# Hybrid decoder layer, one core: the first projection turns raw x in token halves, and the norm's roots are applied to finished column tiles

## The chip, the core and the metric

The kernel is one program on one core of a Trainium2 chip. The metric is the device time in microseconds (us) of one execution. Time before: 1110.12 us, the median of 3 runs (1107.87 to 1110.39).

## The reference

One decoder layer on 1024 tokens of width 1024, in float32. What the change touches is the first line and the users of `proj`:

```
hn = x * rsqrt(mean(x*x, per token) + eps) * mix_norm_w          # one root per token, one weight per channel
proj = hn @ w_in                                                 # 1024 x 2560: q | k | v | xr | gr, 512 columns each
A = differential attention (4 heads, causal, ALiBi) on q, k, v
R = RG-LRU(conv4(xr)) * gelu(gr)                                 # a scan over tokens, per channel
x = x + concat(A, R) @ w_out
x = x + mixture of experts(RMSNorm(x));  out = RMSNorm(x)
```

The root is a factor of each token (row), so it can be applied before the product with `w_in` or after it.

## The kernel before

A product in float32 accuracy is made of three matmuls: each operand is split into a high part (ACT copies it, rounded) and a low part (DVE subtracts the high part), and `split_products` (L62 to 74) issues high*high, high*low and low*high, at lines L69, L71 and L73. So every operand costs one ACT and one DVE pass.

Three blocks follow each other: "project" (`project_and_recur`), "attend" (`attend`), and "moe" (output projection, routing, 32 experts). Order within a block is the order in which each engine's function is written; semaphores join them.

**Head of the project block.** `x` comes as 8 tiles of 128 tokens x 1024 channels (`x_sb`), two in flight: SP issues tile n+2 when tile n is there (L204). Per tile: ACT squares and sums it (`square`, L268), takes the root (L270); DVE takes the reciprocal (L361) and multiplies the tile with root and norm weight in one pass (`scale`, L364); PE transposes its 8 blocks of 128x128 into PSUM (`turn`, L497, `ps_turn`); ACT writes the high part `hT_hi` (`high`, L275), DVE the low part `hT_lo` (`low`, L371). `hT` holds channels on partitions and tokens along the row. Two PSUM buffers alternate.

**Projections.** A "column tile" is 128 columns of `w_in`; `tile(n, c)` is 2 halves of 512 tokens x 8 channel blocks x 3 = 48 matmuls of 512 columns. `part(n, c, h, ks)` does one half of a tile for some channel blocks. The first two tiles' first halves (tokens 0 to 511) are laid between the last four turns; after the last low part PE turns the `rows` of channel constants (L517) and does the second halves. Then come tiles 3 to 10, with `gates(t)` (L538) after tiles 3, 5, 7 and 9. ACT moves each tile from PSUM to its home in SBUF (`evacuate`, L288) and splits the next weights (`split_high`, L283, writing into `k_parts`, whose low half DVE writes into `q_parts`, L377). DVE's `convolve(t)` (L387, L391) and `recur(t)` (L398 to L406), with ACT's `gates(t)` (L294 to L303), make the recurrent branch. After the last low part, DVE and ACT also make `soft`, a softplus of the channel constants (L419 to L440, ACT L315); ACT waits for it before it moves the first tile:

```
act.wait_ge(soft_ready, 1)
for tile in range(10):
    if 0 < tile < 9:
        split_high(...)          # waits for the PSUM tile whose weights it replaces
    ...
    evacuate(tile, home[tile], tile % 4)
```

GpSimd (POOL) only copies the gate weights (L246), and makes the ALiBi bias at the end (L249 to L255). Eight V tiles of 128 tokens close the block (L555 to L557).

**Attend.** While head h is worked on, PE projects the q and k of head h+1 into one PSUM bank, `ps_a`: 12 groups g of 512 tokens ("ahead"). ACT takes the high part at the end of a step (L700), DVE the low part at the start of the next (L728), and only then may PE write the bank again. In some steps (`SPLIT_AT`) ACT and DVE also split the next ahead weights (L705, L753).

Of the kernel before, what the change touches and what calls it, by code (L numbers as in the profile page):

```python
# [5 lines left out]
P = 128  # L6
# [15 lines left out]
CT = 4  # L22
# [55 lines left out]
FIRST_AT = 2  # L78

# [23 lines left out]
def project_and_recur(nc, io, persist):  # L103
# [5 lines left out]
    with ExitStack() as ctx:  # L109
# [25 lines left out]
        stat = sb("stat", [P, 3, TT])  # L135
        eps = sb("eps", [P, 1])
        ps = [ctx.enter_context(nc.psum_tensor(f"ps_proj{n}", [P, 2, HALF], F32)) for n in range(2)]
        ps_t = [ctx.enter_context(nc.psum_tensor(f"ps_turn{n}", [P, 2, HALF], F32)) for n in range(2)]
        junk, xn_sb, norm_w = tmp[0:2], tmp[2:4], tmp[4]
        x_sb = lambda n: qkvT[:, span(n, 1)].rearrange("p o n -> p (o n)")  # L140
# [7 lines left out]
        norm_w_in = sem("norm_w_in")  # L148
        gates_in = sem("gates_in")
        x_in = [sem(f"x_in{n}") for n in range(2)]  # L150
        w_in = [sem(f"w_in{n}") for n in range(2)]
        consts = sem("consts")
# [7 lines left out]
        xn_ready = sem("xn_ready")  # L160
# [31 lines left out]
        def _(sp):  # L192
            for c in range(2):
                sp.dma_start(x_sb(c), io["x"][0][c * P:(c + 1) * P, :]).then_inc(x_in[c], 16)
# [5 lines left out]
            for i in range(1, TT // 2):  # L200
                for c in range(2):

                    sp.wait_ge(x_in[c], i * 16)
                    sp.dma_start(x_sb(i * 2 + c), io["x"][0][bass.ds(i * (2 * P) + c * P, P), :]).then_inc(x_in[c], 16)  # L204
                if i == 1:
                    load(3 * HALF, 1, 0)
# [17 lines left out]
            sp.dma_start(ahead_raw, w_cols[:, :, ahead_cols(0)]).then_inc(raw_here, 16)  # L224
            sp.wait_ge(low_here, 1)
# [3 lines left out]
        def _(pool):  # L229
# [29 lines left out]
        def _(act):  # L259
            link = Link(act, act_own)  # L260
            act.dma_start(norm_w[:, :], io["mix_norm_w"][0].partition_broadcast(P)).then_inc(norm_w_in, 16)
# [4 lines left out]
            def square(i, c):  # L266
# [1898 lines left out]
```

## Time and profile before

| | us |
|---|---|
| median of 3 runs (lowest, highest) | 1110.12 (1107.87, 1110.39) |
| the profiled execution: its time | 1109.41 |
| its span in the trace | 1107.7 |
| project block, 0 to about 205 | PE busy 188 |
| attend block, 205 to 365 | PE busy 148 |
| output projection, routing, experts, 365 to the end | PE busy 721 |

The span is the time from the first to the last instruction in the trace; 1.7 us of the execution lie outside it. In the page, each digit is the busy share of a fortieth of the span; "released by" in a timeline row (`<-`) names what ended an engine's idle time; `x8` means eight instructions merged in one row.

### The profile page before, as it was taken

Reading aid. Unit: us, or ns where it says so; the run is one execution under the profiler, and the core shown is the slowest. Engines: PE = TensorE matmul, PEld = TensorE weight load, DVE = VectorE, ACT = ScalarE, POOL = GpSimd, SP = SyncE. Lnnn points to the kernel's source line nnn. Section 1 sums busy time; section 2 is a strip of 40 time slices with the busy share of each in tenths; the row PEclk is TensorE's granted clock in tenths of the full one; section 3 lists DMA queues with packets and bytes.
Section 4 is the critical chain, followed back from the end, with each engine's and each line's share of the span. In section 5 each row is a group of like instructions: output and inputs, shape, how many; then the busy total and the mean of one; then the engine's idle time right before and its main releaser. Section 6 shows DMA issues by size and latency. Waiting matters only on the chain.

```text
span 1107.7 us, 15658 instructions
## 1 busy us (share of the span) xinstructions
PE 1058.1 (96%) x5257; PEld 863.7 (78%) x5257; DVE 854.5 (77%) x1212; ACT 730.8 (66%) x988; POOL 137.1 (12%) x158
## 2 busy tenths in 40 slices
PE   4999999999998799999999999999999999999994
PEld 3877777777786688878888888888888888888871
DVE  6375564136657777668999999999999999999996
ACT  6355573246558622236788888888888887888863
POOL 1000010000000100002251111212111121211010
PEclk9999999999999899999999999999999999999997
DMA  7111200000012643477989999999999999999797
GB/s 258 41 39 53 69 12 12 27 20 20 22 53 102 231 151 138 153 266 319 395 335 423 395 391 381 378 392 373 386 379 392 379 384 381 382 387 376 292 376 309
DMA packets 62955, 273.35 MB, mean 247 GB/s; under 512 B 13152, under 2 KB 27648, under 8 KB 42432
## 3 DMA queue, kind: packets, MB, share of 16 engines
q1 hardware_dynamic: 53424, 255.20, 60.0%
q0 software_dynamic: 9344, 17.06, 4.2%
q8 instruction: 26, 0.43, 0.1%
q10 hardware_dynamic: 144, 0.52, 0.1%
q14 instruction: 17, 0.14, 0.0%
HBM read 255.97 MB, written 33.55 MB: 261 GB/s over the span
## 4 chain that ended last, share of the span: by engine, by line
PE 61%; DVE 4%; DMA 1%; ACT 1%; issue 0%; SPq 0%; DVEq 0%; POOLq 0%; ACTq 0%
PE ps_moe L69 18%; PE ps_moe L71 18%; PE ps_moe L73 18%; PE ps_moe L1527 2%; PE ps_moe L1572 1%; PE ps_moe L1310 1%; DVE w_lo L1492 1%; DVE wout_lo L1094 1%; DVE qkvT L2034 1%; PE ps_moe L1300 1%; PE ps_moe L2014 0%; DMA y_second<-y_d 0%; DMA y_d<-y_sb,entries 0%; PE ps_moe L1323 0%; PE ps_moe L1293 0%
## 5 line engine op out<-in xcount | busy, mean ns | idle before, releaser
L1492 DVE TENSOR_TENSOR w_lo<-qkvT,w_hi 128x1024 fp32r<-128x1024 f32 x192 | 223.9, 1225 | 3.0 <-ACT w_hi L1488 0.6
L1488 ACT ACTIVATE w_hi<-qkvT 128x1024 fp32r<-128x1024 f32 x192 | 192.5, 1056 | 13.3 <-PE ps_moe L73 13.3
L69 PE MATMUL ps_moe<-w_hi,x_hi 128*128 128x512 f32 x520 | 163.6, 396 | 1.2 <-DVE x_lo L1545 1.1
L71 PE MATMUL ps_moe<-w_lo,x_hi 128*128 128x512 f32 x520 | 160.9, 391 | 0.0
L73 PE MATMUL ps_moe<-w_hi,x_lo 128*128 128x512 f32 x520 | 160.4, 390 | 0.0
L1492 DVE TENSOR_TENSOR w_lo<-gate_up,w_hi 128x1024 fp32r<-128x1024 f32 x128 | 148.2, 1226 | 2.1 <-ACT w_hi L1488 0.4
L1488 ACT ACTIVATE w_hi<-gate_up 128x1024 fp32r<-128x1024 f32 x128 | 126.5, 1056 | 4.9 <-PE ps_moe L73 4.9
L73 PEld LDWEIGHTS ps_moe<-w_hi,x_lo 128*128 128x128 f32 x520 | 97.6, 188 | 21.1
L71 PEld LDWEIGHTS ps_moe<-w_lo,x_hi 128*128 128x128 f32 x520 | 97.6, 188 | 21.0
L69 PEld LDWEIGHTS ps_moe<-w_hi,x_hi 128*128 128x128 f32 x520 | 95.1, 188 | 19.5 <-DVE x_lo L1545 1.3
L69 PE MATMUL ps_moe<-w_hi,h_hi 128*128 128x512 f32 x248 | 79.5, 401 | 0.0
L71 PE MATMUL ps_moe<-w_lo,h_hi 128*128 128x512 f32 x248 | 76.7, 390 | 0.0
L73 PE MATMUL ps_moe<-w_hi,h_lo 128*128 128x512 f32 x248 | 76.7, 390 | 0.0
L1492 DVE TENSOR_TENSOR w_lo<-down,w_hi 128x1024 fp32r<-128x1024 f32 x64 | 75.8, 1223 | 0.8 <-ACT w_hi L1488 0.3
L1488 ACT ACTIVATE w_hi<-down 128x1024 fp32r<-128x1024 f32 x64 | 65.9, 1057 | 7.2 <-PE ps_moe L73 7.2
L1557 DVE TENSOR_TENSOR x_lo<-ps_moe,x_hi 128x1024 fp32r<-128x1024 f32 x31 | 38.0, 1225 | 29.0 <-ACT x_hi L1553 29.0
L69 PE MATMUL ps_proj<-hT_hi,k_parts 128*128 128x512 f32 x160 | 55.0, 409 | 1.6 <-DVE hT_lo L371 1.6
L1553 ACT ACTIVATE x_hi<-ps_moe 128x1024 fp32r<-128x1024 f32 x31 | 31.8, 1025 | 36.3 <-PE ps_moe L1527 36.3
L71 PEld LDWEIGHTS ps_moe<-w_lo,h_hi 128*128 128x128 f32 x248 | 46.6, 188 | 10.2
L73 PEld LDWEIGHTS ps_moe<-w_hi,h_lo 128*128 128x128 f32 x248 | 46.5, 188 | 10.0
L1028 ACT ACTIVATE qkvT<-x_sb 128x1024 f32<-128x1024 f32 x8 | 8.5, 1060 | 69.4 <-DVE x_sb L1102 69.4
L73 PE MATMUL ps_proj<-hT_hi,q_parts 128*128 128x512 f32 x160 | 52.9, 395 | 0.0
(288 smaller groups left out, 1989.2 us busy)
## 6 DMA issues: line engine op xcount, KB each, us to landing
qkvT<-in_w_exp_gate SPq DMA_DIRECT2D x32, 1024.0 KB, 8.7
qkvT<-in_w_exp_up SPq DMA_DIRECT2D x32, 1024.0 KB, 16.0
gate_up<-in_w_exp_gate SPq DMA_DIRECT2D x32, 1024.0 KB, 8.9
gate_up<-in_w_exp_up SPq DMA_DIRECT2D x32, 1024.0 KB, 15.8
qkvT<-in_w_exp_down SPq DMA_DIRECT2D x16, 2048.0 KB, 15.9
down<-in_w_exp_down SPq DMA_DIRECT2D x16, 2048.0 KB, 15.7
hn_d<-qkvT SPq DMA_DIRECT2D x16, 512.0 KB, 3.7
w_raw<-in_w_in SPq DMA_DIRECT2D x6, 1024.0 KB, 5.8
```

The costliest lines, as they stand in the source:

```text
L69: nc_mm(o, lh, rh[h], start=start, stop=False)
L71: nc_mm(o, lh, rl[h], start=False, stop=False)
L73: last = nc_mm(o, ll, rh[h], start=False, stop=stop)
L1094: dve.tensor_tensor(wout_lo[:, k], wout_raw[:, k], wout_hi[:, k].bitcast(F32), ALU.subtract).then_inc(wout_split, 1)
L1300: mm = pe.transpose(ps_h[:, k // 4, (k % 4) * P:(k % 4 + 1) * P], x2_sb[:, n % 2, k * P:(k + 1) * P], ident[:, :])
L1310: mm = pe.matmul(ps_r[:, AT_LOGITS:AT_LOGITS + NG + NE], x2T[:, n % 2, k], w_rt[:, k], start=k == 0, stop=k == KT - 1)
L1488: act.activation(two(w_hi, r), raw_unit(u, par), ACT.Copy).then_inc(q.split_high, 1)
L1492: dve.tensor_tensor(two(w_lo, r), raw_unit(u, par), two(w_hi, r).bitcast(F32), ALU.subtract).then_inc(q.split_low, 1)
L1527: mm = pe.transpose(ps_t[:, k // 4, (k % 4) * P:(k % 4 + 1) * P], x_sb[:, par, k * P:(k + 1) * P], ident[:, :])
L1553: act.activation(x_hi[:, par], turned_rows(ps_t[:, :, :]), ACT.Copy).then_inc(q.x_high, 1)
L1557: dve.tensor_tensor(x_lo[:, par], turned_rows(ps_t[:, :, :]), x_hi[:, par].bitcast(F32), ALU.subtract).then_inc(q.x_ready, 1)
L1572: mm = pe.transpose(ps_t[:, 0, f * P:(f + 1) * P], h_sb[:, f * P:(f + 1) * P], ident[:, :])
```

## The change

- **x loads:** all 8 tiles are asked for at once, each with its own semaphore; the first weight tile is loaded as two halves, behind x tiles 0 and 3.
- **Turning:** PE transposes x as it comes. A turn is now one channel block of 4 token tiles (4 transposes into one bank of 512 columns, 4 banks in rotation), 8 for each token half. The norm weight is turned into a column (`norm_col`) and multiplied in by the same ACT and DVE passes that make the high and low parts; `scale` is gone.
- **Order on PE:** `part` is issued one channel block at a time between turns; the first tile's second half ends with the last turns, and the channel constants are turned after it.
- **Roots:** ACT squares tiles as it has time; one root and one reciprocal for all 8 tiles after the last low part. SP writes the 1024 roots to DRAM (`root_d`), waits, and reads them back broadcast to all partitions (`root_rows`). POOL multiplies each of the 10 column tiles in its home by `root_rows`; convolution, gelu and the q/k splits wait for that (`rooted`). The V tiles get the root as the scale of their evacuation. SP's later weight loads stand behind the two root transfers.
- **Attend:** a second broadcast keeps the roots; for each ahead group DVE multiplies PSUM by the roots into SBUF (which frees the bank), ACT copies the high part, POOL subtracts for the low part. ACT's copy moves to the start of the next step, behind the weight split.

The lines taken away from `square`, `high`, `scale`, `low` and `turn`, and their old calls, stand in the kernel above; a line of "..." marks what is left out.

```diff
-        stat = sb("stat", [P, 3, TT])
+        stat, root_rows = persist["token_stat"], qkvT[:, 1]
...
         def _(sp):
-            for c in range(2):
-                sp.dma_start(x_sb(c), io["x"][0][c * P:(c + 1) * P, :]).then_inc(x_in[c], 16)
...
+            for n in range(TT):
+                sp.dma_start(x_sb(n), io["x"][0][n * P:(n + 1) * P, :]).then_inc(x_in[n], 16)
+                if n in (0, 3):
+                    c = n // 3
+                    sp.dma_start(w_raw[:, 0, :, c * P:(c + 1) * P],
+                                 w_cols[:, :, 3 * HALF + c * P:3 * HALF + (c + 1) * P]).then_inc([w_first, w_in[0]][c], 16)
+            load(4 * HALF, 2, 1)
...
-            load(4 * HALF, 2, 1)
...
+            sp.wait_ge(root_ready, 1)
+            sp.dma_start(persist["root_d"].rearrange("(t p) -> p t", p=P), stat[:, 2, :], allow_slow_non_contiguous=True).then_inc(root_out, 16)
+            sp.wait_ge(root_out, 16)
+            sp.dma_start(root_rows, persist["root_d"].partition_broadcast(P)).then_inc(root_in, 16)
             for c in range(2):
                 load((3 + c) * HALF + 2 * P, c + 3, c)
...
+            sp.wait_ge(lru_done, CT + 1)
+            sp.dma_start(persist["root_rows"][:, :], persist["root_d"].partition_broadcast(P)).then_inc(persist["roots_kept"], 16)
...
-            with pool.Fori(0, CT) as t:
+            pool.wait_ge(root_in, 16)
+            for tile in range(10):
+                pool.wait_ge(proj_out, tile + 3)
+                pool.tensor_tensor(home[tile], home[tile], root_rows, ALU.mult).then_inc(rooted, 1)
+                t = tile - 1
+                if not 0 <= t < CT:
+                    continue
...
                 pool.wait_ge(gates_done, t + 1)
-                pool.tensor_copy(gate_cur[:, :, :], gate_w[:, bass.ds(t, 1)].rearrange("p o g j -> p (o g) j")).then_inc(cur_ready, 1)
+                pool.tensor_copy(gate_cur[:, :, :], gate_w[:, t]).then_inc(cur_ready, 1)
...
+            def square(n):
+                act.wait_ge(x_in[n], 16)
+                link(act.activation(junk[n % 2][:, :], x_sb(n), ACT.Square, accum_out=stat[:, 0, n:n + 1]))
+            def high(half, k):
+                act.wait_ge(turned, half * KT + k + 1)
+                act.activation(hT_hi[:, k, half * HALF:(half + 1) * HALF], turn_banks[k % 4], ACT.Copy,
+                               scale=norm_col[:, k:k + 1]).then_inc(hi_out, 1)
...
-                act.wait_ge(proj_out, gate_tile[t] + 3)
+                act.wait_ge(rooted, gate_tile[t] + 1)
...
+            square(0)
+            act.wait_ge(w_first, 16)
+            act.activation(w_hi[:, 0], w_raw[:, 0, :, 0:P], ACT.Copy).then_inc(w_hi_ready, 1)
+            square(1)
+            square(2)
+            act.wait_ge(norm_ready, 1)
+            for half in range(2):
+                for k in range(KT):
+                    if half == 0 and k == 4:
+                        act.wait_ge(w_in[0], 16)
+                        act.activation(w_hi[:, 1], w_raw[:, 0, :, P:2 * P], ACT.Copy).then_inc(w_hi_ready, 1)
+                    high(half, k)
+                if half == 0:
+                    for n in range(3, 6):
+                        square(n)
+            for n in range(6, TT):
+                square(n)
+            link(act.activation(stat[:, 1, :], stat[:, 0, :], ACT.Sqrt, bias=eps[:, 0:1], scale=1.0 / D))
+            act.sem_inc(squares_done, 1)
             act.wait_ge(chan_ready, 2)
             act.activation(soft[:, 2, :], soft[:, 1, :], ACT.Exp, scale=-1.0).then_inc(exp_ready, 1)
             act.wait_ge(soft_ready, 1)
...
-                act.activation(v_nat[:, j], ps[j % 2][:, (j // 2) % 2], ACT.Copy).then_inc(proj_out, 1)
+                act.activation(v_nat[:, j], ps[j % 2][:, (j // 2) % 2], ACT.Copy, scale=stat[:, 2, j:j + 1]).then_inc(proj_out, 1)
...
+            def low(half, k):
+                dve.wait_ge(hi_out, half * KT + k + 1)
+                at = slice(half * HALF, (half + 1) * HALF)
+                dve.scalar_tensor_tensor(out=hT_lo[:, k, at], in0=turn_banks[k % 4], scalar=norm_col[:, k:k + 1],
+                                         in1=hT_hi[:, k, at].bitcast(F32), op0=ALU.mult, op1=ALU.subtract).then_inc(lo_out, 1)
...
-                dve.wait_ge(proj_out, x_tile[t] + 3)
+                dve.wait_ge(rooted, x_tile[t] + 1)
...
+            dve.wait_ge(norm_turned, 1)
+            dve.tensor_copy(norm_col[:, :], turn_banks[3][:, 0:KT]).then_inc(norm_ready, 1)
+            dve.wait_ge(norm_ready, 1)
+            split_low(1, 0)
+            for half in range(2):
+                for k in range(KT):
+                    if half == 0 and k == 4:
+                        split_low(2, 1)
+                    low(half, k)
+            dve.wait_ge(squares_done, 1)
+            dve.reciprocal(stat[:, 2, :], stat[:, 1, :]).then_inc(root_ready, 1)
...
+            def turn(half, k):
+                pe.wait_ge(lo_out, half * KT + k + 1)
+                for n in range(4):
+                    if k == 0:
+                        pe.wait_ge(x_in[half * 4 + n], 16)
+                    last = pe.transpose(turn_banks[k % 4][:, n * P:(n + 1) * P],
+                                        x_sb(half * 4 + n)[:, k * P:(k + 1) * P], ident[:, :])
                 last.then_inc(turned, 1)
             def part(n, c, h, ks):
                 for k in ks:
+                    pe.wait_ge(lo_out, 4 + h * KT + k + 1)
                     last = split_products(pe, [ps[c % 2][:, h, :]], w_hi[:, c % 2, k, :], w_lo[:, c % 2, k, :],
                                           [hT_hi[:, k, h * HALF:(h + 1) * HALF]],
                                           [hT_lo[:, k, h * HALF:(h + 1) * HALF]], k == 0, k == KT - 1)
                 return last
...
+            pe.wait_ge(norm_in, 16)
+            pe.transpose(turn_banks[3][:, 0:KT], norm_rows, ident[0:KT, 0:KT]).then_inc(norm_turned, 1)
+            pe.wait_ge(norm_ready, 1)
+            for k in range(4):
+                turn(0, k)
+            pe.wait_ge(w_lo_ready, 1)
+            for k in range(KT):
+                part(1, 0, 0, [k])
+                if k < 4:
+                    turn(0, k + 4)
+            pe.wait_ge(w_lo_ready, 2)
+            for k in range(KT):
+                part(2, 1, 0, [k])
+                if k > 3:
+                    turn(1, k - 4)
+            for k in range(KT):
+                if k < 4:
+                    turn(1, k + 4)
+                last = part(1, 0, 1, [k])
+            last.then_inc(proj_done, 1)
+            pe.wait_ge(lo_out, 4 + 2 * KT)
...
-            for c in range(2):
-                part(c + 1, c, 1, range(KT)).then_inc(proj_done, 1)
+            part(2, 1, 1, range(KT)).then_inc(proj_done, 1)
...
+            def low(g):
+                pool.wait_ge(ahead_high, g + 1)
+                pool.tensor_tensor(ahead_home(g, 1), ahead_full(g), ahead_home(g, 0).bitcast(F32), ALU.subtract).then_inc(ahead_out, 1)
             for h in range(1, HEADS):
+                for g in range(4 * h - 8 if h > 1 else 0, 4 * h - 4):
...
+                if (g := LAST_AT.get(step - 1)) is not None:
+                    act.wait_ge(ahead_read, g + 1)
+                    need(act, scores_done, g // 4 * TT)
+                    act.activation(ahead_home(g, 0), ahead_full(g), ACT.Copy).then_inc(ahead_high, 1)
...
-                if (g := LAST_AT.get(step)) is not None:
-                    act.wait_ge(ahead_done, g + 1)
-                    need(act, scores_done, g // 4 * TT)
-                    act.activation(ahead_home(g, 0), ps_a[:, :], ACT.Copy).then_inc(ahead_high, 1)
...
-                    dve.wait_ge(ahead_high, g + 1)
-                    dve.tensor_tensor(ahead_home(g, 1), ps_a[:, :], ahead_home(g, 0).bitcast(F32),
-                                      ALU.subtract).then_inc(ahead_out, 1)
+                    tokens = slice(g % 2 * HALF, (g % 2 + 1) * HALF)
+                    if g == 0:
+                        dve.wait_ge(persist["roots_kept"], 16)
+                    dve.wait_ge(ahead_done, g + 1)
+                    need(dve, ahead_out, g - 1)
+                    dve.tensor_tensor(ahead_full(g), ps_a[:, :], root_rows[:, tokens], ALU.mult).then_inc(ahead_read, 1)
...
-                    need(pe, ahead_out, g)
+                    need(pe, ahead_read, g)
```

How the order changes at three places. First PE, from its first instruction (`ps_turn` is the transposes' PSUM, `ps_proj` the products'). Before:

```order
L497 MATMUL ps_turn<-ident,scratch_51 128x128 x40
L69 MATMUL ps_proj<-hT_hi,k_parts 128x512
L71 MATMUL ps_proj<-hT_lo,k_parts 128x512
L73 MATMUL ps_proj<-hT_hi,q_parts 128x512
L69 MATMUL ps_proj<-hT_hi,k_parts 128x512
```

Now:

```order
L530 MATMUL ps_turn<-ident,tmp 128x8
L517 MATMUL ps_turn<-ident,qkvT 128x128 x16
L69 MATMUL ps_proj<-hT_hi,k_parts 128x512
L71 MATMUL ps_proj<-hT_lo,k_parts 128x512
L73 MATMUL ps_proj<-hT_hi,q_parts 128x512
L517 MATMUL ps_turn<-ident,qkvT 128x128 x4
L69 MATMUL ps_proj<-hT_hi,k_parts 128x512
```

The first product stood behind 40 transposes of 5 token tiles and now stands behind 16, of 4 token tiles. Second ACT, where the turning ends and the tiles' evacuation begins. Before:

```order
L275 ACTIVATE hT_hi<-ps_turn 128x8x128 x3
L315 ACT_TABLE_LOAD
L315 ACTIVATE soft<-soft 128x4
L288 ACTIVATE mixT<-ps_proj 128x1024
L283 ACTIVATE k_parts<-w_raw 128x1024
```

Now:

```order
L290 ACTIVATE hT_hi<-ps_turn,norm_col 128x512 x8
L286 ACTIVATE scratch_51,token_stat<-qkvT 128x1024 x2
L338 ACTIVATE token_stat<-token_stat,eps 128x8
L341 ACT_TABLE_LOAD
L341 ACTIVATE soft<-soft 128x4
L303 ACTIVATE mixT<-ps_proj 128x1024
L298 ACTIVATE k_parts<-w_raw 128x1024
```

Two squares and the common root have come in ahead of the table load. Third POOL, in the project block, behind its gate weight loads. Before, a loop of the copy at L246 stood alone; now:

```order
L258 TENSOR_TENSOR mixT<-mixT,qkvT 128x1024 x2
L264 COPY gate_cur<-gate_w 128x256
L258 TENSOR_TENSOR mixT<-mixT,qkvT 128x1024
L264 COPY gate_cur<-gate_w 128x256
L258 TENSOR_TENSOR mixT<-mixT,qkvT 128x1024
L264 COPY gate_cur<-gate_w 128x256
```

Two root products stand ahead of the first copy of gate weights, and each later copy alternates with a product.

## Rows read from the trace of the kernel before

**Rows 1.** The page, part 1: busy time of each engine

```profile
PE 1058.1 (96%) x5257; PEld 863.7 (78%) x5257; DVE 854.5 (77%) x1212; ACT 730.8 (66%) x988; POOL 137.1 (12%) x158
```

**Rows 2.** Waits of PE, 0 to 60 us: total, times, longest

```profile
PE ps_turn L497 <- DVE scratch L364: 9.1, 1, 9.1
PE ps_turn L497 <- DVE hT_lo L371: 5.1, 3, 2.3
```

**Rows 3.** Stretches: length, busy of PE, PEld, DVE, ACT, POOL; clock, DMA, GB/s

```profile
3.00:6.00 3.00, 0.00 (x0) 0.00 (x0) 0.00 (x0) 0.12 (x1) 2.44 (x4) 1.00 0.99 392
9.00:25.20 16.20, 9.46 (x40) 7.98 (x40) 12.73 (x16) 12.44 (x22) 0.85 (x1) 1.00 0.84 273
...
365.00:1107.70 742.70, 721.52 (x3480) 595.16 (x3480) 658.77 (x862) 526.49 (x601) 120.26 (x127) 0.99 0.88 341
```

**Rows 4.** Timeline of PE in the head: start, length, instruction

```profile
14.78 1.94 PE L497 MATMUL ps_turn<-ident,scratch 128*128 128x128 f32 x8 [2.08 <-DVE hT_lo L371]
...
25.22 0.79 PE L69 MATMUL ps_proj<-hT_hi,k_parts 128*128 128x512 f32 x1 [1.63 <-DVE hT_lo L371]
...
29.65 0.63 PE L71 MATMUL ps_proj<-hT_lo,k_parts 128*128 128x512 f32 x1
...
30.07 0.63 PE L73 MATMUL ps_proj<-hT_hi,q_parts 128*128 128x512 f32 x1
...
34.35 1.04 PE L497 MATMUL ps_turn<-ident,scratch 128*128 128x128 f32 x8
...
35.14 0.47 PE L69 MATMUL ps_proj<-hT_hi,k_parts 128*128 128x512 f32 x1
...
52.96 0.61 PE L69 MATMUL ps_proj<-hT_hi,k_parts 128*128 128x512 f32 x2
```

**Rows 5.** Timeline of SP's queue: the first x issues, and the next ones

```profile
0.78 0.86 SPq L194 DMA_DIRECT2D qkvT<-in_x  x2
...
5.81 1.87 SPq L204 DMA_DIRECT2D qkvT<-in_x  x2
```

**Rows 6.** Groups by shape, 0 to 365 us: busy, mean ns, idle before

```profile
L700 ACT ACTIVATE q_parts<-ps_a 128x512 fp32r<-128x512 f32 x6 | 3.6, 598 | 10.7 <-PE ps_a L73 10.7
L747 DVE SCALAR_TENSOR_TENSOR prob<-prob,coef 128x512 f32<-128x512 f32 x4 | 3.0, 753 | 0.1
```

**Rows 7.** Timeline from the turned channel constants to the third tile's weights

```profile
41.73 0.24 PE L517 MATMUL ps_turn<-ident,rows 32*128 32x32 f32 x1
...
46.07 0.17 DVE L440 TENSOR_SCALAR soft<-soft 128x4 f32<-128x4 f32 x1
...
48.70 1.05 ACT L283 ACTIVATE k_parts<-w_raw 128x1024 fp32r<-128x1024 f32 x1
...
49.78 1.23 DVE L377 TENSOR_TENSOR q_parts<-w_raw,k_parts 128x1024 fp32r<-128x1024 f32 x1 [3.54 <-ACT k_parts L283]
```

**Rows 8.** DMA issues, 363 to 385 us: KB each, median us to landing

```profile
norm_t<-in_ffn_norm_w SPq DMA_DIRECT2D x1, 4.0 KB, 2.8
...
ffn_w<-in_ffn_norm_w SPq DMA_DIRECT2D x1, 512.0 KB, 4.6
```

**Rows 9.** Timeline of POOL, and of DVE beside it

```profile
163.49 1.90 POOL L255 TENSOR_SCALAR bias<-bias 128x1024 f32<-128x1024 f32 x1
203.62 1.04 POOL L669 TENSOR_SCALAR bias_odd<-bias 128x1024 f32<-128x1024 f32 x1 [38.24 <-POOLq L109]
...
162.41 2.06 DVE L456 TENSOR_TENSOR k_parts<-qkvT,k_parts 128x1024 fp32r<-128x1024 f32 x1
```

**Rows 10.** Timeline: the first tile's convolution (DVE) and the first gates (PE)

```profile
57.82 3.92 DVE L391 SCALAR_TENSOR_TENSOR scratch<-mixT,chan,scratch 128x1023 f32<-128x1023 f32 x3
...
63.84 3.59 PE L538 MATMUL ps_turn<-scratch,gate_cur 128*128 128x512 f32 x8
```

**Rows 11.** Waits of PE, 205 to 320 us (all of them)

```profile
PE ps_a L69 <- DVE q_parts L728: 1.8, 2, 0.9
PE ps_a L69 <- DVE k_parts L728: 0.8, 1, 0.8
```

**Rows 12.** Timeline: DVE takes the weight split ahead of the ahead group

```profile
211.68 1.23 DVE L753 TENSOR_TENSOR ahead_w<-qkvT,ahead_w 128x1024 fp32r<-128x1024 f32 x1 [20.16 <-ACT ahead_w L705]
212.82 0.68 DVE L728 TENSOR_TENSOR q_parts<-ps_a,q_parts 128x512 fp32r<-128x512 f32 x1
```

More of the change, by code:

```diff
@@ L78 @@
 FIRST_AT = 2
+ROOT_AT = 225216
 def ahead_cols(f):
@@ L147, in project_and_recur @@
         rows_in = sem("rows_in")
-        norm_w_in = sem("norm_w_in")
+        norm_in = sem("norm_in")
         gates_in = sem("gates_in")
-        x_in = [sem(f"x_in{n}") for n in range(2)]
+        x_in = [sem(f"x_in{n}") for n in range(TT)]
         w_in = [sem(f"w_in{n}") for n in range(2)]
+        w_first = sem("w_first")
         consts = sem("consts")
@@ L406, in recur @@
                 dve.tensor_tensor(mixT[:, t], mixT[:, t], r_sb[:, :], ALU.mult).then_inc(lru_done, 1)
-            scale(0, 0)
-            scale(0, 1)
-            for n in range(TT):
-                if n + 2 < TT:
-                    scale((n + 2) // 2, n % 2)
-                low(n // 2, n % 2)
-                if n in (2, 4):
-                    split_low(n // 2, n // 2 - 1)
+            dve.wait_ge(norm_turned, 1)
[9 more added lines that the diff above has]
+            dve.reciprocal(stat[:, 2, :], stat[:, 1, :]).then_inc(root_ready, 1)
             dve.wait_ge(chan_t, 1)
@@ L486, in _ @@
         def _(pe):
-            for free, n in ((turned, 2), (lo_out, 2), (proj_done, 2), (proj_out, 2), (gates_done, 1), (gates_read, 1)):
+            for free, n in ((lo_out, 4), (proj_done, 2), (proj_out, 2), (gates_done, 1), (gates_read, 1)):
                 pe.sem_inc(free, n)
             pe.wait_ge(consts, 1)
-            def turn(i, c):
-                pe.wait_ge(xn_ready, i * 2 + (c + 1))
-                pe.wait_ge(lo_out, i * 2 + (c + 1))
-                for k in range(KT):
-                    last = pe.transpose(ps_t[c][:, k // 4, (k % 4) * P:(k % 4 + 1) * P],
-                                        xn_sb[c][:, k * P:(k + 1) * P], ident[:, :])
+            def turn(half, k):
[5 more added lines that the diff above has]
+                                        x_sb(half * 4 + n)[:, k * P:(k + 1) * P], ident[:, :])
                 last.then_inc(turned, 1)
@@ L506, in part @@
                 return last
-            for n in range(TT):
-                turn(n // 2, n % 2)
-                if n > 3:
-                    pe.wait_ge(lo_out, TT // 2 + 2)
-                    pe.wait_ge(w_lo_ready, n // 2 - 1)
-                    part(n // 2 - 1, n // 2 - 2, 0, range(4 * (n % 2), 4 * (n % 2) + 4))
-            pe.wait_ge(lo_out, TT + 2)
+            pe.wait_ge(norm_in, 16)
[19 more added lines that the diff above has]
+            pe.wait_ge(lo_out, 4 + 2 * KT)
             pe.wait_ge(rows_in, 80)
@@ L598, in attend @@
         ahead_done = sem("ahead_done")
+        ahead_read = sem("ahead_read")
         ahead_high = sem("ahead_high")
@@ L670, in _ @@
                                    ALU.mult, ALU.mult).then_inc(bias_ready, 1)
+            for g in range(AHEAD - 4, AHEAD):
+                low(g)
         @block.scalar
@@ L2089, in build @@
         persist["prob"] = nc.alloc_sbuf_tensor_at("prob", [P, 3, 2, SEQ], F32, offset=nc.sbuf_base - 12 * SEQ * 4)
+        persist["root_rows"] = nc.alloc_sbuf_tensor_at("root_rows", [P, SEQ], F32, offset=ROOT_AT)
+        persist["root_d"] = nc.dram_tensor("root_d", (SEQ,), F32).ap()
         persist["ahead_raw"] = qkvT[:, 7].rearrange("p (k n) -> p k n", n=P)
-        for name in ("raw_here", "high_here", "low_here"):
+        for name in ("roots_kept", "raw_here", "high_here", "low_here"):
             persist[name] = ctx.enter_context(nc.semaphore(name))
```

65 lines of the change are left out of this document (19 added, 46 removed).

## Prediction, made before the changed kernel was run

> **What bounds the kernel now.** I read the page first: PE is busy 96% of the span [rows 1], so the question is where PE is idle or slow, not how busy ACT and DVE are. The stretches show where: to the end PE is busy 721.5 of 742.7 us [rows 3], in a part that the change leaves alone, while from 9 to 25.2 us it is busy only 9.5 of 16.2, and before 9 us not at all. PE's waits then name the causes: 9.1 us for DVE's first `scale`, which waits for x, square, root and reciprocal, and 5.1 us in three waits for `low` [rows 2]. The timeline shows the third cost. Matmuls of 512 columns start 0.42 us apart at 29.65 and 30.07, and eight transposes take 1.94 us at 14.78; from 30.5 matmuls start 0.23 apart and eight transposes cost 35.14 - 34.35 = 0.79, with the switch about 0.9 [rows 4]. 512 columns in 0.42 us is the 1.2 GHz level, in 0.23 the 2.4 GHz level, though the clock column reads 1.00 in the head [rows 3]. PE had worked without a pause since 25.22 when it rose, 5.3 us. Tile 3, the first full column tile, starts at 52.96 [rows 4]. All behind it is a chain of PE work with little idle time, so what the head gives reaches the end, unless a later wait eats it.
>
> **The head, step by step.** I call P the end of the first tile's second half.
> *x.* Before, tiles 2 and 3 were asked for only when tiles 0 and 1 had come, at 5.81 [rows 5]. Now the first 4 x tiles and one weight half, 5 x 512 KB, with about 0.3 MB of gate weights, move back to back: 2.9 MB at the 392 GB/s of the stretch from 3 to 6 us [rows 3] is 7.4 us. Three transfers of 512 KB (1.57 MB, 4.0 us at that rate) brought the first tile at 5.81, so the flow began at about 1.8. That gives 9.2; 1.3 for the last receipt and the weights' 512-byte runs makes 10.5 (ends 9.5 and 12.5). The first turn's last transpose ends 0.25 later, 10.75.
> *PE.* Behind it, to P, stand 15 turns of 4 transposes, at 0.48 us (half of 0.79 and the switch) 7.2 us, and 24 triples of matmuls at 0.68, 16.4 us: 23.6 at full clock. The first 5.3 us run at half speed and give 2.65, so P = 10.75 + 5.3 + 20.9 = 37.0.
> *Does ACT or DVE hold it up?* One turn and one triple take PE 1.16 us; ACT's high part of 512 columns takes 0.6 and DVE's three-operand pass 0.75 [rows 6], so both keep up. The three squares between the halves (1.25 each) stand beside 6 us of PE work. Removed `scale` (8 of 1.3 us) frees DVE. This part I cost at nothing; if that cover fails, 0.4 us for each of 8 turns.
> *The softplus chain comes out of hiding.* Before, the channel constants were turned at 41.73, `soft` was done at 46.24, and the first tile only at 47.4, so ACT waited for PE. Now the constants are turned at P, when the first tile is done already, and ACT may not move it before `soft` is ready. By the old rows, from the turn of the constants: first evacuation, then the third tile's weight split by ACT (48.70 in the old order, now about 47.2), DVE's half 1.23, together 7.9 us [rows 7]. Two squares, the root and the table load in front of ACT's exponential add 0.4. PE has only 0.3 + 5.5 us of work (the second tile's second half). It stalls 2.5 us, and tile 3 starts at P + 8.3 = 45.3 instead of 52.96: **-7.7**.
>
> **The roots.** The trace shows no product on POOL and no write of single elements, so both are bounded.
> *Round trip.* 1024 elements of 4 bytes took 2.8 us from issue to landing as a load, and a broadcast of 512 KB 4.6 [rows 8]. With 0.7 for root, reciprocal and issue, `root_rows` lands at P + 8.1. Low end P + 7; the high end is open, since the rows show only a load. The Trainium skill (DMA: Bandwidth & Descriptors, Specifications) says that transfers below 512 B do a read-modify-write; no row here shows a store of such runs, and by the load's row it costs nothing more.
> *Product.* A one-input pass of 1024 on POOL took 1.04 us alone and 1.90 beside DVE [rows 9]. One input alone, 1.04, is the low end, twice the disturbed pass, 3.8, the high one; I take 2.1, two undisturbed passes. By the Trainium skill (GPSIMD Engine Reference, Elementwise — side-by-side cycle accounting) a two-input pass of 2048 takes 4497 ns, so an estimate of 2.25; the sum would be the same.
> *Collision.* DVE's two-input pass took 2.06 instead of 1.23 while POOL read [rows 9]. The Trainium skill (SBUF — State Buffer, Who interferes with whom) says that such a pair excludes each other; the rows agree, and it speaks against 22 products on POOL. So each product may hold DVE up by its length. Who waits: the tightest place is the first gates. Products of tiles 0 and 1 end at P + 12.3; DVE's split for tile 4 ends by P + 11.4, then the convolution, 0.8 + 3.9 and its start 0.6 [rows 10], ends between P + 17 and P + 18.5. PE wants it at P + 8.3 + 10.9 = P + 19.2 (52.96 to 63.84 before, [rows 4, 10]). I take **+0.5**. Later convolutions wait for products that stand behind POOL's copies, which wait for gates; they come up to 4 us later but had about 17 us before the gates. The q and k tiles come 2 to 3 us later, with some 3 us in hand before their first scores. SP's weight loads behind the round trip come by P + 10, wanted at P + 19. All these cost nothing while those margins stand.
>
> **Attend.** PE waits 2.6 us for `ps_a`, three times 0.9, in the steps with a weight split [rows 11]: DVE took the split at 211.68 first, for which ACT had been late behind its own copy, and then the low part [rows 12]. Now the split no longer stands behind the bank's end, and one DVE pass of 0.7 frees the bank: -2.6. Twelve POOL differences of about 1.1 beside DVE may take some back, between 0 and 2.6: +0.6. Sum **-2.0**.
>
> **Sum.** -7.7 + 0.5 - 2.0 = -9.2 against the profiled execution: 1109.41 - 9.2 = 1100.2. The median of the runs is 0.7 above that execution, so I give 1100.9.
>
> **Rivals.**
> 1. *The forecast*, 0.60: 1097.5 to 1104.5. The ends are x at 9.5 or 12.5, the clock 1.5 earlier or later (0.8 us), attend at -3 or 0.
> 2. *POOL is late*, 0.14: products of 3.8 us put the first convolution behind by 3.4 and the margin of 1 is gone; +2.5 there and attend's gain lost: 1104 to 1107. For it: the undisturbed 1.04 grows to 1.90 [rows 9]. Against: DVE is idle for long parts of each tile.
> 3. *More comes back*, 0.12: the clock is up after the first turns and the stall stays at 1 us: 1095 to 1097.5.
> 4. *The loads don't come faster*, so the change doesn't do what it says, 0.07: a queue of ten transfers serves each no sooner, and the fourth tile lands at 17 (at the 273 GB/s of [rows 3] with its pauses): 6.5 us of the head's gain are lost, 1106.5 to 1109.
> 5. *The roots come too late*, 0.07, the slower side: one mechanism, the store of 1024 single elements. Every us beyond a landing at P + 9 is a us of PE waiting at the first gates. From 10 us more than the load's 2.8 it eats the whole gain; at 16 us more the kernel takes 1116.
> The Trainium skill's read-modify-write (above) would be such a cause; it gives no time.
>
> **How the numbers follow.** A measurement of this kernel tells about 0.3%, 3.3 us, from no change; that puts the bounds at 1106.8 and 1113.4. Rivals 1 to 3 end below the first: faster 0.87. Rival 4 gives 0.07 of no change, mostly at its edge; rival 5 counts as slower, 0.06, and 0.01 of it as no change. For 8 in 10 the range takes the forecast, all of rival 2 and most of 3: 1096 to 1107.
>
> **What would show it.** Right: the fourth x tile in by 10 to 12 us; PE without a wait from there to P near 37; a wait of PE for DVE's split of about 2.5 us ahead of the third tile, which starts near 45; the first gates within 11 us behind it, plus 0.5; no wait for `ps_a`; POOL's products at 2 to 2.5 us. Wrong: a head in which turns wait for `low`; root transfers of more than 12 us together; a convolution that starts later than P + 14; or an expert stage of another length than 742.7 us to the end, since the head's gain only counts if that stage keeps its time.

## The result, and the profile after

The changed kernel takes 1114.88 us (median of 10 runs, 1112.19 to 1118.93); the kernel before takes 1110.26 beside it (10 runs). The ratio is 1.0049, 95% interval 1.0037 to 1.0062: slower, where the forecast was 1100.9 and faster. The profiled execution has a span of 1110.8 us against 1107.7, 3.1 of the 4.6 us between the medians. (The spans of the other nine runs of the changed kernel lie between 1110.4 and 1117.2, so the profile shows one of the short ones; experiment 8 has the trace of a longer execution.)

The engines' sums hardly differ from [rows 1], except GpSimd's:

```profile
PE 1056.0 (95%) x5258; PEld 861.1 (78%) x5258; DVE 862.8 (78%) x1206; ACT 733.0 (66%) x989; POOL 179.0 (16%) x180
```

So the question is again where PE waits. All its waits of the first 300 us in the kernel after (`<-` and what it waited for: total, times, longest); they answer to [rows 2] and [rows 11]:

```profile
PE ps_turn L517 <- DMA qkvT<-in_x: 8.1, 4, 3.3
PE ps_turn L572 <- DVEq L409: 5.7, 1, 5.7
PE ps_proj L588 <- ACT qkvT L303: 3.3, 1, 3.3
PE ps_turn L530 <- DMA tmp<-in_mix_norm_w: 3.3, 1, 3.3
PE ps_proj L69 <- DVE q_parts L393: 2.3, 1, 2.3
PE ps_t L853 <- DVEq L768: 1.2, 1, 1.2
```

The waits for `scale` and `low` are gone, and so are those for `ps_a`. Three are new behind the head: 2.3 us at tile 3 (forecast), 5.7 us at the first gates (L572 waits for the end of the first convolution), and 3.3 us at the second V tile (L588 waits for the evacuation of tile 10).

The first new wait costs more than its length. PE in the kernel after, by stretches (length, busy of PE, PEld, DVE, ACT, POOL; granted clock as a share of 2.4 GHz, DMA share, GB/s):

```profile
42.00:45.00 3.00, 2.04 (x9) 1.34 (x8) 0.83 (x5) 1.98 (x3) 0.00 (x0) 1.00 0.00 0
45.00:48.00 3.00, 1.70 (x6) 1.43 (x7) 2.34 (x2) 1.85 (x2) 0.00 (x0) 0.89 0.00 0
48.00:51.00 3.00, 3.00 (x9) 2.29 (x9) 0.11 (x1) 0.00 (x0) 0.00 (x0) 0.55 0.43 97
51.00:54.00 3.00, 3.00 (x15) 2.47 (x14) 0.00 (x0) 0.00 (x0) 0.56 (x1) 1.00 0.99 273
60.00:63.00 3.00, 0.00 (x0) 0.00 (x0) 2.93 (x3) 2.39 (x3) 2.76 (x1) 1.00 0.01 3
63.00:66.00 3.00, 1.23 (x2) 0.72 (x3) 2.85 (x3) 0.00 (x0) 0.58 (x1) 0.73 0.02 5
66.00:69.00 3.00, 3.00 (x6) 1.24 (x6) 2.93 (x4) 0.00 (x0) 0.00 (x0) 0.70 0.00 0
```

PE paused from 44.0 to 46.3; just behind it the granted clock reads 0.55, nearly the 1.2 GHz level, and 9 matmuls fit in 3 us where 15 did. After the pause of 5.7 us it reads 0.73 and 0.70. Tile 3 takes 12.7 us (46.3 to 59.0) instead of 10.9, and the eight matmuls of the first gates 5.2 instead of 3.6 [rows 10], 1.6 more.

Why the first convolution is late, in order of time (start, length, instruction; idle before). First SP's queue in the kernel after:

```profile
38.30 0.38 SPq L222 DMA_DIRECT2D root_d<-token_stat  x1
48.71 0.33 SPq L224 DMA_DIRECT2D qkvT<-root_d  x1
```

POOL, which waits for the broadcast:

```profile
53.44 4.74 POOL L258 TENSOR_TENSOR mixT<-mixT,qkvT 128x1024 f32<-128x1024 f32 x2 [47.99 <-DMA qkvT<-root_d]
58.13 0.86 POOL L264 COPY gate_cur<-gate_w 128x256 f32<-128x256 f32 x1
60.24 3.34 POOL L258 TENSOR_TENSOR mixT<-mixT,qkvT 128x1024 f32<-128x1024 f32 x1 [1.25 <-ACT mixT L303]
```

DVE, which waits for POOL's first product:

```profile
55.86 2.86 DVE L403 TENSOR_SCALAR scratch<-mixT,chan 128x1024 f32<-128x1024 f32 x1 [7.75 <-POOL mixT L258]
58.76 5.89 DVE L407 SCALAR_TENSOR_TENSOR scratch<-mixT,chan,scratch 128x1023 f32<-128x1023 f32 x3
```

The store of the roots was issued at 38.30; the broadcast, which waits for it, went out at 48.71: 10.4 us for 4 KB. The broadcast landed at 53.4 and POOL's first product ended at 55.8. DVE's convolution takes 3.92 us for its three long passes [rows 10] and 0.81 for the first one when nothing disturbs it. Here it took 8.8, because its first pass waited out the second product and one of the next the third. It ended at 64.65; PE had wanted it at 59.0.

The third wait, 100 us later, is also made of a product that comes late and of collisions. DVE in the kernel after:

```profile
123.24 2.87 DVE L403 TENSOR_SCALAR qkvT<-mixT,chan 128x1024 f32<-128x1024 f32 x1 [3.03 <-POOL mixT L258]
...
137.48 3.24 DVE L422 TENSOR_TENSOR mixT<-mixT,scratch 128x1024 f32<-128x1024 f32 x1
140.64 1.21 DVE L393 TENSOR_TENSOR q_parts<-w_raw,k_parts 128x1024 fp32r<-128x1024 f32 x1
```

ACT, which splits the V weights and then works up to the evacuation of tile 10:

```profile
142.19 1.02 ACT L303 ACTIVATE qkvT<-ps_proj 128x1024 f32<-128x1024 f32 x1 [4.17 <-PE ps_proj L73]
147.27 3.91 ACT L351 ACTIVATE wv_hi<-w_raw 128x1024 fp32r<-128x1024 f32 x4 [4.05 <-DMA w_raw<-in_w_in]
...
164.15 1.01 ACT L303 ACTIVATE qkvT<-ps_proj 128x1024 f32<-128x1024 f32 x1
```

The last convolution waited 3.03 us for its product, then its first pass waited out the next one (2.87 for 0.81). DVE's last pass of the recurrence behind it met POOL's eighth product (137.16 to 139.64) and took 3.24 instead of 1.22. Behind it stands the weight split of tile 10, whose end frees the buffer for the V weights. It ended at 141.85, where the kernel before had it at 133.33: 8.5 us later, with PE only 2.5 later there (V tiles from 156.32, before from 153.78). ACT waited 4.05 us for the load of the V weights, then went through copies and the last gates before it came to the evacuation that PE wanted (164.15). Before, that evacuation ended at 158.45 and PE began the second V tile at 159.22, so the margin was 0.8 us. DVE's split and ACT's evacuation in the kernel before:

```profile
132.11 1.22 DVE L377 TENSOR_TENSOR q_parts<-w_raw,k_parts 128x1024 fp32r<-128x1024 f32 x1
...
157.44 1.01 ACT L288 ACTIVATE qkvT<-ps_proj 128x1024 f32<-128x1024 f32 x1
159.42 0.60 ACT L331 ACTIVATE qkvT<-ps_proj 128x512 f32<-128x512 f32 x1 [0.97 <-PE ps_proj L557]
```

Milestones, profiled executions (us): the first sigmoid of the first gates, the odd bias at the start of attend, the first load of the router's weights at the start of the last block, the end of the span.

| kernel | first sigmoid | attend | router's load | end | from attend to end |
|---|---|---|---|---|---|
| before | 67.5 | 203.6 | 363.4 | 1107.7 | 904.1 |
| after | 70.0 | 209.9 | 366.4 | 1110.8 | 900.9 |
| difference | +2.5 | +6.3 | +3.0 | +3.1 | -3.2 |

The attend block itself is 3.3 us shorter, and the stretch behind it as long as before (744.3 and 744.4).

### The profile page after: what moved, and what is told of

It reads as the page before. It is cut to its first block, busy times and chain, and to the rows that moved or that the text cites. A ratio compares the mean times of both kernels' runs of the same rounds, so it can differ in the third digit from the quotient of the medians.

```text
span 1110.8 us, 15665 instructions
## 1 busy us (share of the span) xinstructions
PE 1056.0 (95%) x5258; PEld 861.1 (78%) x5258; DVE 862.8 (78%) x1206; ACT 733.0 (66%) x989; POOL 179.0 (16%) x180
## 4 chain that ended last, share of the span: by engine, by line
PE 61%; DVE 4%; DMA 1%; ACT 1%; issue 0%; SPq 0%; DVEq 0%; POOLq 0%; ACTq 0%
PE ps_moe L69 18%; PE ps_moe L71 18%; PE ps_moe L73 18%; PE ps_moe L1576 2%; PE ps_moe L1621 1%; PE ps_moe L1359 1%; DVE w_lo L1541 1%; DVE wout_lo L1143 1%; DVE qkvT L2083 1%; PE ps_moe L1349 1%; DMA y_d<-y_sb,entries 1%; PE ps_moe L2063 0%; DMA y_second<-y_d 0%; PE ps_moe L1372 0%; PE ps_moe L1342 0%
## 5 line engine op out<-in xcount | busy, mean ns | idle before, releaser
L1537 ACT ACTIVATE w_hi<-down 128x1024 fp32r<-128x1024 f32 x64 | 65.9, 1057 | 7.2 <-PE ps_moe L73 7.2
L1555 POOL COPY y_entry<-entries 128x1 int32 x28 | 34.8, 1242 | 122.4 <-ACT y_sb L1634 122.4
```

The source lines that it names most:

```text
L1537: act.activation(two(w_hi, r), raw_unit(u, par), ACT.Copy).then_inc(q.split_high, 1)
L1555: pool.tensor_copy(copy[:, par:par + 1], entries[:, span(chunk, 1)]).then_inc(ready, 1)
```

## The experiments

In the texts VectorE is DVE, ScalarE is ACT, TensorE is PE and GpSimd is POOL of the rows. Ratios are to the kernel before, with the 95% interval in brackets.

**1. The roots turned and stored in rows.** TensorE turns the eight columns of roots, and the store moves 8 runs of 512 B instead of 1024 single elements.

```
-dma_start(root_d.rearrange("(t p) -> p t", p=P), stat[:, 2, :])
+pe.transpose(ps_t[1][0:TT, 0, 0:P], stat[:, 2, :], ident)
+dve.tensor_copy(rows[0:TT, :], ps_t[1][0:TT, 0, 0:P])
+dma_start(root_d.rearrange("(t p) -> t p", p=P), rows[0:TT, :])
```

> Theory A (the loss is made by the late roots: the store of 1024 single elements takes 10.4 us, so GpSimd's first product starts at 53.4): with the roots turned on TensorE and stored as 8 rows of 512 B the store takes about 3 us, the broadcast lands near 46, the first convolution is done before tile 3 ends at 59, the wait of 5.7 us at the first gates and the 1.6 us of half clock behind it go, while the wait of 3.3 us at the first V tile stays: about 1107.5 us, ratio to before 0.997 to 0.998. Theory B (GpSimd's products cost too much and stop VectorE, whenever the roots come): first convolution still slow, a wait of 2 us or more is left at the first gates, and the ratio stays above 1.001.

Measured: 1105.23 us, ratio 0.9967 (0.9953 to 0.998). SP's queue:

```profile
39.01 0.29 SPq L224 DMA_DIRECT2D root_d<-rows  x1
40.24 0.33 SPq L226 DMA_DIRECT2D qkvT<-root_d  x1
```

1.2 us instead of 10.4. The first product starts at 44.7; the wait at the first gates is gone; that of 3.3 us at the V tile stays, as theory A says. The products still disturb VectorE (2.64 for 0.81), now inside the margin. The gain is larger than either theory stated. This one edit turns the change from slower to faster: 9.65 us between the medians, 7.8 between the two profiled spans.

**2. The products on VectorE, the roots as late as in the change.**

```
-pool.tensor_tensor(home[tile], home[tile], root_rows, ALU.mult)
+dve.tensor_tensor(home[tile], home[tile], root_rows, ALU.mult)   # ahead of convolve(t), recur(t)
```

> All ten products on VectorE, the roots as late as in the changed kernel (53.4). Theory B: product 1.2 us and a convolution of 4.7 us undisturbed, done at 59.4 where it was 64.6: the wait at the first gates falls from 5.7 to about 0.6 us, and the V weights are split in time again (the wait of 3.3 us at the first V tile falls under 1): 1106 to 1108 us, ratio 0.996 to 0.998. Theory A with only the roots to blame: the wait at the first gates stays over 3 us and the ratio over 1.001. Rival to both: ten products of 1.2 us make VectorE late later on, and PE waits in the stretch from 70 to 150 us.

Measured: 1103.62 us, ratio 0.9949 (0.9934 to 0.9963). DVE at the first convolution:

```profile
53.04 1.23 DVE L395 TENSOR_TENSOR mixT<-mixT,qkvT 128x1024 f32<-128x1024 f32 x1 [5.04 <-DMA qkvT<-root_d]
54.42 0.81 DVE L403 TENSOR_SCALAR scratch<-mixT,chan 128x1024 f32<-128x1024 f32 x1 [0.15 <-DVE mixT L395]
55.27 3.92 DVE L407 SCALAR_TENSOR_TENSOR scratch<-mixT,chan,scratch 128x1023 f32<-128x1023 f32 x3
```

Done at 59.2, with the roots at 53.0. PE waits 0.3 us at the first gates and not at all at the V tile. So the late roots alone cost 0.3 us, and the products alone nothing at that place (experiment 1): the wait of 5.7 us needs both, and either cure removes it. Neither theory was right alone, and both kernels came out faster than either had it. VectorE's 12 us more of work cost nothing that PE waits for. The V wait, which stayed in experiment 1 and is gone here, comes from the products on GpSimd.

**3. The constants worked out in the head,** between the eighth turned block and the second half.

```
+if k == 4: pe.transpose(ps[1][:, 1, 0:32], rows, ident[0:32, 0:32])   # was behind the first tile
+if half == 0: constants()                                              # the softplus chain on VectorE
```

> The chain of small operations on the gates' constants is moved into the head, before the eighth column block, so that nothing of it stands behind the first tile. Theory C (the stall of 2.3 us and the half clock behind it are what the gain was lost to): tile 3 starts at 43.9 instead of 46.3 at full clock, 4 us come back, about 1111 us, ratio 1.000 to 1.001. Theory A or B: tile 3 starts as early, but the first gates wait for roots and products as before, until 64.6: the wait there grows from 5.7 to about 10 us, and the time stays within 1 us of the changed kernel's, ratio 1.003 to 1.005.

Measured: 1117.69 us, ratio 1.0074 (1.0059 to 1.0088), slower than the change by 2.8 us, outside the range of either theory. PE has no pause at tile 3, and waits 9.8 us at the first gates. During that pause the clock falls to its lower level altogether (the columns as above):

```profile
57.00:60.00 3.00, 0.31 (x2) 0.00 (x0) 1.70 (x1) 1.95 (x2) 3.00 (x2) 1.00 1.07 361
60.00:63.00 3.00, 0.00 (x0) 0.00 (x0) 2.93 (x3) 1.42 (x2) 3.00 (x3) 0.52 0.34 107
63.00:66.00 3.00, 0.00 (x0) 0.00 (x0) 2.96 (x2) 0.00 (x0) 1.65 (x1) 0.50 0.00 0
66.00:69.00 3.00, 1.84 (x2) 0.84 (x3) 2.85 (x3) 0.00 (x0) 0.00 (x0) 0.50 0.00 0
69.00:72.00 3.00, 3.00 (x8) 1.40 (x6) 2.89 (x4) 0.00 (x0) 0.00 (x0) 0.77 0.00 0
```

What I had missed: the constants made the head longer (PE waited 1.0 us for their rows, and ScalarE loaded two tables ahead of the roots), so the roots were stored at 41.1 instead of 38.3. The first gates began 2.4 us later (67.2 instead of 64.8), and the span is 2.4 longer. The end of the convolution sets the time at the first gates, and what PE does earlier ahead of it is worth nothing. This is rival 5's rule, each us of the roots about a us of PE, seen at a second point.

**4. The kernel before, with all of x asked for at once.**

```
-sp.wait_ge(x_in[c], i * 16)
+x_in = [sem(f"x_in{n}") for n in range(TT)]     # eight loads, no waits between them
```

> The kernel before with all eight loads of x asked for at once and nothing else changed. ScalarE waited 1.7, 0.2 and 1.9 us for x between the tiles of the head. If these waits set the head's pace, tile 3 starts 2 to 3.5 us sooner than at 52.96 and the ratio is 0.997 to 0.998 (and the turning of raw x is worth only the other 4 us of the 6.7 gained there). If the chain square, root, scale, turn, split of one token tile sets it, under 1 us comes back and the ratio is 0.999 to 1.000.

Measured: 1109.40 us, ratio 0.9991 (0.9982 to 1.0000). The constants are turned at 40.2 instead of 41.7 and the first sigmoid comes at 65.9 instead of 67.5: 1.6 us, between the two cases, and 0.8 between the medians, whose interval reaches 1. So of the 6.7 us by which tile 3 starts earlier in the change, the loads make some 1.6; the rest, by subtraction, is left to turning raw x by token halves.

**5. Roots in rows, GpSimd's eighth product held** until VectorE has split the last weights.

```
+if tile == 7: pool.wait_ge(w_lo_ready, 10)
```

> The kernel with the roots stored in rows (1105.2 us), and GpSimd's product of the eighth tile held until VectorE has split the weights of the tenth. Theory: the wait of 3.3 us at the first V tile comes from that product alone, which lies before VectorE's last product of a recurrence (137.5, 3.2 us where it took 1.2) and so delays the split behind it, the release of the buffer, the load and the copy of the V weights by 2 us, while the slack of before was under 1. Then the wait falls by about 2 us to 1.3 or less and the time to about 1103, ratio 0.994 to 0.995. If the V weights are late for another reason (VectorE behind since the first convolutions), the wait stays at 3 and the ratio at 0.997.

Measured: 1104.61 us, ratio 0.9953 (0.9939 to 0.9966). DVE's pass takes 1.23 again (L426), and PE's wait at the V tile falls to 1.2:

```profile
130.60 1.23 DVE L426 TENSOR_TENSOR mixT<-mixT,scratch 128x1024 f32<-128x1024 f32 x1
131.74 1.22 DVE L397 TENSOR_TENSOR q_parts<-w_raw,k_parts 128x1024 fp32r<-128x1024 f32 x1
```

2.1 of the 3.3 us are this one collision's. The last convolution still waits 3.02 us for its product and is then held up (2.87 for 0.81); that this makes the other 1.2 us was not tested by itself. The time fell by less: against experiment 1 the ratio moves by 0.0014 and the intervals overlap. In the two traces the stretch from the first sigmoid to attend is 2.0 us shorter (137.9, 139.9), but here x's fourth tile came 0.7 us later and the sigmoid 1.2. The wait is shown, its 2 us in the time are not.

**6. Roots in rows, constants before the first turn,** their rows asked for by ScalarE's queue.

```
-sp.dma_start(rows[at:at + n, :], flat)
+act.dma_start(rows[at:at + n, :], flat)          # at the start
+constants(); split_low(1, 0)                     # before the first turn
```

> Roots stored in rows, and the rows of the gates' constants asked for by ScalarE's queue at the start, turned and worked out before the first turn, while TensorE waits for x. If the stall of 2.2 us behind the first tiles and the half clock behind it (0.75 and 0.68 in the two slices from 45 to 51) are one loss, both go: tile 3 starts at 43.5 and ends near 54.5 where it ended near 58; the first convolution then has about 1 us less than it needs. About 3 to 4 us less than with the rows alone (1105.2): 1101.5, ratio 0.9925 to 0.994. If the clock falls anyway (the stretch before is what it answers to), 2 us: ratio 0.9945 to 0.9955. If the constants' chain makes the head late, nothing: 0.9965.

Measured: 1104.99 us, ratio 0.9957 (0.9943 to 0.9971), in time as the weakest of the three cases, in ratio just outside the middle one. The pause at tile 3 and the low clock behind it are gone (1.00 from 39 to 60 us), but the first tile ends at 39.3, not 37.4 as in experiment 1. Of this, 0.8 us is x, whose fourth tile came later. The rest is clock: matmuls stand 0.24 apart only from 18.9 on, in experiment 1 from 16.0 on. The first sigmoid comes 1.2 us earlier. That was lost again at the V tile, where the same pause of 3.2 us now pulled the clock down (experiment 1: 1.00 throughout). PE by stretches in this kernel (length, busy of PE; clock, DMA share, GB/s):

```profile
153.00:156.00 3.00, 0.19 (x1) 0.91 0.00 0
156.00:159.00 3.00, 3.00 (x8) 0.52 0.00 0
159.00:162.00 3.00, 3.00 (x15) 1.00 0.37 150
```

**7. All three: roots in rows, constants first, products on VectorE.** The edits are those above.

> Roots stored in rows, constants first, and all ten products on VectorE. From the kernel with VectorE's products and late roots (1103.6) the stall of 2.3 and the half clock of 1.8 us go, and nothing is lost elsewhere: about 1099.5 us, ratio 0.990 to 0.992. Rival: once TensorE runs through, VectorE with 12 us more of work is late for a gate or a weight split between 70 and 150 us, and 2 us of it come back: 0.993.

Measured: 1100.63 us, ratio 0.9912 (0.9897 to 0.9927), 1 us more than expected and within its ratio. PE runs from the first turn to attend with no wait but the last x; the first sigmoid comes at 59.2, attend at 195.5 and the router's first load at 352.0. That is 11.4 us ahead of the kernel before, but its span is only 7.5 shorter: the stretch behind took 748.2 us instead of 744.3. There PE waits for loads of the experts' results (`y_second`) for 7.8 us instead of 4.6. The traces of experiments 4, 5 and 9 have 7.7 to 8.5 there too, the others 5.1 to 5.6; why is open.

**8. The price of small transfers,** in the changed kernel, one after the other from 174.7 us.

```
+stat -> probe_d0: 1024 elements of 4 B;  stat -> probe_d1: 128 runs of 32 B
+root_rows[0:8, 0:128] -> probe_d2: 8 runs of 512 B;  probe_d0 -> stat: 1024 elements of 4 B;  512 elements of 4 B
```

> The changed kernel with five transfers of 4 KB or less, one after the other, in a quiet stretch (from 170 us on): 1024 single elements stored again, 128 runs of 32 bytes stored, 8 runs of 512 bytes stored, 1024 single elements loaded, 512 single elements stored. If the price is the number of pieces written, in whatever state: about 10, 3, 2.5, 3 to 9 and 6 us. If the 10.4 us at 38 us were a matter of that moment (the queues just emptied of x and weights), the first comes back in under 5 us here.

The kernel itself took 1117.08 us, in one run. The issues on SP's queue, each of which waits for the transfer before it:

```profile
174.68 0.37 SPq L247 DMA_DIRECT2D probe_d<-token_stat  x1
...
185.53 0.33 SPq L247 DMA_DIRECT2D probe_d<-token_stat  x1
186.95 0.29 SPq L247 DMA_DIRECT2D probe_d<-root_rows  x1
188.17 0.36 SPq L247 DMA_DIRECT2D token_stat<-probe_d  x1
190.50 0.71 SPq L247 DMA_DIRECT2D probe_d<-token_stat  x1
```

Storing 1024 single elements took 10.9 us, 128 runs of 32 B 1.4, 8 runs of 512 B 1.2, loading 1024 single elements 2.3. The store's price is the same at both moments, 38 and 175 us, and it is the store's alone: pieces of the same size and number cost 4.7 times as much to write as to read. All three stores move 4 KB, so size and number of pieces change together, and the runs don't tell which of them counts. The last transfer's end can't be read from the profile, so whether half the elements cost half stays open.

Up to 174 us this is the changed kernel, and its waits are nearly the same (2.3, 6.0 and 3.2 us). But the clock at and behind the last two is lower. Its stretches, columns as in the first table of stretches:

```profile
63.00:66.00 3.00, 0.69 (x1) 0.50 (x2) 2.82 (x3) 0.00 (x0) 0.00 (x0) 0.50 0.00 0
66.00:69.00 3.00, 3.00 (x5) 1.13 (x4) 2.93 (x4) 0.00 (x0) 0.00 (x0) 0.50 0.03 5
69.00:72.00 3.00, 3.00 (x6) 1.22 (x5) 2.22 (x2) 0.00 (x0) 0.00 (x0) 0.58 0.00 0
...
168.00:171.00 3.00, 3.00 (x10) 2.34 (x9) 2.82 (x1) 0.15 (x1) 1.84 (x2) 0.58 0.00 0
```

The first gates take 6.8 us instead of 5.2, the first sigmoid comes at 72.1 instead of 70.0, and attend at 213.4 instead of 209.9; from there to the end it is 900.8 us (900.9). So the same pauses in the same code cost 3.5 us more here.

**9 and 10. The best head, with the products on VectorE, and on GpSimd** with the eighth held. Against experiment 7 ScalarE's exponential stands behind its second square, and the first weight split ahead of the constants.

> As the kernel with all three (1100.6 us), with ScalarE's exponential behind the second square and the table for the square root loaded in its gap after the sixth, and the first weight split ahead of the constants, so that the head is not held back (there the first tile's end came at 39.1, with the constants behind it at 38.1). About 1 us less: 1099.6, ratio 0.990 to 0.991. If the arrival of x sets the head anyway, no change: 0.991 to 0.992.

> The same head and early roots, the products left on GpSimd as in the change, the eighth held until the weights of the tenth column block are split. Theory: with the roots early the products cost what they stop on VectorE, and that is on the path at two places only, 1 us at the first gates and 1.2 us at the first V tile. So 2 to 3 us more than with VectorE's products: about 1102, ratio 0.992 to 0.9935. If the half clock follows one of these pauses (0.52 in one slice of 3 us behind the V wait in the kernel with constants first), 1.5 more: 0.994 to 0.995.

Measured: 1101.10 us, ratio 0.9916 (0.9902 to 0.9929), and 1102.06, ratio 0.9922 (0.9909 to 0.9936). The first brought nothing over 7: the first tile's end moved to 38.4 only (39.1), less than the runs scatter. The second keeps pauses of 1.0 us at the gates and 1.1 at the V tile, and is within the intervals of the first: with early roots the products may stay where the change put them. Experiments 7, 9 and 10 beat both kernels, the one before by 8 to 9 us (each against its runs beside them) and the changed one by 13 to 14.

## Why the prediction was wrong, step by step

- *x and the head.* Right in kind: PE runs through from 12.99 us, no turn waits for `low`, and P came at 38.1 (37.0). x's fourth tile was there at 13.0, behind even the late end of 12.5: the term mis-sized is the rate, since five loads and the gate weights came slower than the 392 GB/s of [rows 3] (302 from 3 to 6 us after). The clock gave some of it back: it was up sooner than I had put it, with matmuls 0.23 apart from 16.65 on.
- *The softplus chain.* Right: a stall of 2.3 us (2.5), tile 3 at P + 8.2 (8.3), 46.3: -6.7 where I had -7.7. What I didn't price is the clock behind that stall: 1.8 us more in tile 3.
- *The roots' round trip.* **This step failed.** I had priced a store of 1024 elements by the load of 1024 elements, 2.8 us, called the high end open, and gave the case 7 in 100. It took 10.4. The Trainium skill (DMA: Bandwidth & Descriptors, Specifications) says that transfers below 512 B do a read-modify-write; it was cited and set aside by the load's row. Its direction was right: the runs of 512 B took 1.2 us; but those of 32 B took 1.4, so that rule alone doesn't give the price. Roots at P + 15.3, not P + 8.1. From there my own rule (each us beyond P + 9 is one of PE) gives 6.3; 5.7 came, and 1.6 of low clock. Two of my signs of being wrong came true with it: the root transfers took 15.0 us together (my limit was 12), and the convolution started at P + 17.8 (P + 14). But 6.3 us on 1100.9 would have been 1107.2, no change; that the kernel is slower took the other losses below as well.
- *The product and the collision.* 2.1 us was near (2.35 to 2.5 alone, 3.3 beside DVE). That a product holds DVE up by its length was foreseen, but I let the first convolution meet none of it; it met two, 4.0 us. Experiments 1 and 2 show that this and the late roots had to come together. The Trainium skill (SBUF — State Buffer, Who interferes with whom) has the mechanism, an exclusive lock between the two engines; the 0.81 us pass that took 2.86 agrees.
- *"All these cost nothing while those margins stand."* Wrong at one place I hadn't listed: the V weights. They hang on DVE's last split by way of a buffer and a load, and before, the evacuation that PE wants there was in time by 0.8 us. Now that split comes 6.0 us later against PE: 2.0 are the last collision, the others begin with the last convolution, which waited for its product and was held up by the next. Experiment 5 takes 2.1 of the 3.3 us back. The convolutions and the q and k tiles did stay hidden.
- *Attend.* Right in mechanism, and more than I had: no wait for `ps_a` is left, and the block is 3.3 us shorter (2.0), with GpSimd's differences taking nothing back. 2.6 of these are the waits; the other 0.7 I can't place. This rests on the two traces; no run undid that part alone. The stretch behind it kept its time, 744.4 us against 744.3.

The sum as measured: -6.7 head, +1.8 clock, +5.7 and +1.6 at the gates, +3.8 between there and attend, -3.2: +3.0, against 3.1 of the spans. The gains came whole: -9.9, where the forecast had -7.7 and -2.0. What was lost is 12.9 us in three places: 1.8 of clock behind tile 3's stall, 7.3 at the gates, and 3.8 behind them, of which 3.3 are the V tile's wait. (The chances had a slip: rivals 1 to 3 make 0.86 for faster, not 0.87.)

## What to carry over

Price a store with a store: where the trace has only a load of the same pieces, the write's price is an open bound, and if the path waits for it, it is better to make the edit that removes the question (turn the data, then write runs of 512 B). A product moved to GpSimd costs what it stops on VectorE at the tightest place downstream; so follow every buffer that VectorE frees to its next load, not only the data. And don't speed up what stands ahead of a wait until the wait's own chain is shorter.

## What the runs showed that I had not expected

A pause of TensorE can cost most of its length again in clock: 1.8 us behind 2.3 (0.89 and 0.55 in two stretches), and in the pause of 9.8 us the clock fell to 0.50 while it still lasted and read 0.77 in the stretch behind. But not always: the pause of 3.3 us at the V tile left the clock at 1.00 in the change and in experiment 1, and pulled it to 0.52 for one stretch in experiment 6. It isn't the kernel that decides: experiment 8 runs the changed kernel's code up to there, has the same pause (3.2 us), and reads 0.85 and then 0.58. What tells these apart the runs do not show; the same pause is worth a range, not a number.
